# The last token tile's output product: low and high parts in one stationary block

## What was changed

The last tile's high and low parts, 32 columns each, lie side by side as one stationary block of 64 columns. One pass of this block over the high weights gives high x high in PSUM rows 0 to 31 and low x high in rows 32 to 63; the pass of the high part over the low weights adds to rows 0 to 31. Two matmuls stand where three stood, 32 instead of 48 for the tile. ScalarE copies rows 32 to 63 to SBUF, and VectorE, which added the bank to the residual, then adds that copy too.

```diff
--- before.py
+++ after.py
@@ -1797,7 +1797,8 @@
     both = sb("slots_by_expert", [EE, 2, SLOTS])
     by_slot = sb("lists_by_slot", [P, 2, EE])
     lists = sb("list_pairs", [P, 2, 32 + E])
-    m_last = sb("merged_last", [P, KT, 2, LAST_M], F32R)
+    m_last = sb("merged_last", [P, KT, 2 * LAST_M], F32R)
+    low_rows = sb("low_part_rows", [P, BANK])
     pick = sb("pick", [P, 4, E])
     assert sb.at <= g.merge_rest_at + 2 * GROUP * WCH * 4 + 4 * T * 4 + 3 * HALF * 4, sb.at
     raw = g.w_out
@@ -1808,8 +1809,8 @@
      aft, af_act, own, bd, btd, hst0, hst1, gained, slots, issued) = S(
         "rt_o_hi rt_o_lo rt_hin0 rt_hin1 rt_cin rt_prod rt_h2 rt_sq rt_mean rt_root rt_scale rt_hn rt_st0 rt_st1 rt_trn "
         "rt_t_front rt_t_back rt_lmm rt_lg rt_exp rt_aff rt_afft rt_af_act rt_own rt_both rt_both_turned rt_hst0 rt_hst1 rt_gained rt_slots rt_issued")
-    shifted, top_first, top_second, top_last, val_rows, last_kept = S(
-        "rt_shifted rt_top_first rt_top_second rt_top_last rt_val_rows rt_last_kept")
+    shifted, top_first, top_second, top_last, val_rows, last_kept, low_out, low_added = S(
+        "rt_shifted rt_top_first rt_top_second rt_top_last rt_val_rows rt_last_kept rt_low_out rt_low_added")
     hin, st, hst, sgs = [hin0, hin1], [st0, st1], [hst0, hst1], [sg0, sg1]
     pieces = [token_pieces(t0, m, io["x_prompt"][0], io["x_sample"][0], io["meta_tokens"]) for t0, m in TOK_TILES]
     total = [[0, 0]]
@@ -1952,6 +1953,11 @@
             if i >= 2:
                 act.wait_ge(st[i % 2], 16 * (i // 2))
             for b in range(2):
+                if i == NTOK - 1:
+                    act.wait_ge(prod, 2 * i + b + 1)
+                    if b:
+                        act.wait_ge(h2d, 2 * i + 1)
+                    act.activation(low_rows[0:m, :], acc[i % 2][b][m:2 * m, :], ACT.Copy).then_inc(low_out, 1)
                 act.wait_ge(h2d, 2 * i + b + 1)
                 act.activation(hn[i % 2][0:m, b * BANK:(b + 1) * BANK], h[i % 2][0:m, b * BANK:(b + 1) * BANK], ACT.Square,
                                accum_out=ss[0:m, b, i:i + 1]).then_inc(sq, 1)
@@ -2037,8 +2043,14 @@
             if b == 0:
                 dve.wait_ge(hin[i % 2], total[i + 1][i % 2])
             dve.wait_ge(prod, 2 * i + b + 1)
-            nc.vector.tensor_tensor(h[i % 2][0:m, b * BANK:(b + 1) * BANK], acc[i % 2][b][0:m, :],
-                                    h[i % 2][0:m, b * BANK:(b + 1) * BANK], ALU.add).then_inc(h2d, 1)
+            row = h[i % 2][0:m, b * BANK:(b + 1) * BANK]
+            added = nc.vector.tensor_tensor(row, acc[i % 2][b][0:m, :], row, ALU.add)
+            if i == NTOK - 1:
+                added.then_inc(low_added, 1)
+                dve.wait_ge(low_out, b + 1)
+                dve.wait_ge(low_added, b + 1)
+                added = nc.vector.tensor_tensor(row, row, low_rows[0:m, :], ALU.add)
+            added.then_inc(h2d, 1)
 
         def mean_of(i):
             m = TOK_TILES[i][1]
@@ -2199,7 +2211,7 @@
         pool.wait_ge(gd, 2 * KT)
         pool.wait_ge(m_lo, 2 * KT)
         for x, part in enumerate((mhi, mlo)):
-            nc.gpsimd.tensor_copy(m_last[:, :, x, :], part[:, :, LAST_T0:T].bitcast(F32)).then_inc(last_kept, 1)
+            nc.gpsimd.tensor_copy(m_last[:, :, x * LAST_M:(x + 1) * LAST_M], part[:, :, LAST_T0:T].bitcast(F32)).then_inc(last_kept, 1)
         pool.wait_ge(slots, 2)
         pool.wait_ge(trn, NTOK)
         pool.wait_ge(hnd, NTOK)
@@ -2211,6 +2223,17 @@
         nc.gpsimd.memset(g.issue_mark[0:1, :], 0.0).then_inc(issued, 1)
 
     def tensor(pe):
+        def last_tile_step(b, k):
+
+            out, cols = acc[(NTOK - 1) % 2][b], slice(b * BANK, (b + 1) * BANK)
+
+            def high():
+                return nc.tensor.matmul(out[0:LAST_M, :], m_last[:, k, 0:LAST_M], olo[:, k, cols], start=False, stop=False)
+            if k:
+                high()
+            both_parts = nc.tensor.matmul(out[0:2 * LAST_M, :], m_last[:, k, :], ohi[:, k, cols], start=(k == 0), stop=(k == KT - 1))
+            return both_parts if k else high()
+
         def product(i, b, ks=range(KT)):
             t0, m = TOK_TILES[i]
             if i < 2 and b == 0:
@@ -2225,10 +2248,9 @@
                     pe.wait_ge(m_lo, 2 * KT)
                 if i == NTOK - 1:
                     pe.wait_ge(last_kept, 2)
-                    rows = [m_last[:, k, x, :] for x in range(2)]
-                else:
-                    rows = [mhi[:, k, t0:t0 + m], mlo[:, k, t0:t0 + m]]
-                last = three_passes(nc, acc[i % 2][b][0:m, :], rows[0], rows[1],
+                    last = last_tile_step(b, k)
+                    continue
+                last = three_passes(nc, acc[i % 2][b][0:m, :], mhi[:, k, t0:t0 + m], mlo[:, k, t0:t0 + m],
                                     ohi[:, k, b * BANK:(b + 1) * BANK], olo[:, k, b * BANK:(b + 1) * BANK], k == 0, k == KT - 1)
             if ks[-1] == KT - 1:
                 last.then_inc(prod, 1)
```

## The program it belongs to

```python
h = h + merged @ w_out[i]                      # the product that the change touches
h = h + _expert_choice(_rmsnorm(h, norm_ffn_g[i]), w_router[i], ...)

def _expert_choice(hn, w_router, w_gate, w_up, w_down):
    aff = jax.nn.softmax(jnp.matmul(t, w_router), axis=-1)
    g, idx = lax.top_k(aff.T, cap)             # each of 16 experts picks cap tokens of a group
    xe = t[idx]
    hid = jax.nn.silu(xe @ w_gate) * (xe @ w_up)
    ye = (hid @ w_down) * g[..., None]
    out = jnp.zeros_like(t).at[idx].add(ye)
```

## Baseline

| | |
|---|---|
| median of 3 runs | 1871.23 us (1871.07 to 1871.9) |
| the profiled execution | time 1870.5 us, span 1868.7 us |
| TensorE / VectorE / ScalarE busy in the span | 98% / 80% / 63% |
| last tile's output product | about 726.8 to 740.9 us of the span |
| granted TensorE clock, 735 to 741 us | 1.00 |
| granted TensorE clock, 741 to 750 and 750 to 757 us | 0.68 and 0.68 |
| granted TensorE clock, 757 to 765 us | 1.00 |
| 44 identity products before the experts | 749.98 to 757.09 us in the chain of waits |
| first product of an expert | 759.39 us |
| TensorE's waits after 750 us | 1.5 us in all, once, for the first expert's turned rows |

### Profiler output for the unedited kernel

The page is one execution under the profiler, slowest core; times in us unless marked ns, Lnnn a source line. Parts: engine busy times, 40 slices in busy tenths (PEclk is TensorE's granted clock), DMA queues, the critical chain, the costliest instruction groups (busy, mean ns, idle before and its releaser), DMA issues.

```text
span 1868.7 us, 25561 instructions
## 1 busy us (share of the span) xinstructions
PE 1830.8 (98%) x9458; PEld 1445.5 (77%) x9458; DVE 1495.0 (80%) x1515; ACT 1186.1 (63%) x1338; POOL 314.0 (17%) x223
## 2 busy tenths in 40 slices
PE   9999999989998998999999999999999999999997
PEld 8999778879998986777777777777777777777774
DVE  6753566678874526899999999999999999999997
ACT  5235565545552314777777777777777877777776
POOL 3124212245642500000000000110010110010010
PEclk9999999999999999999999999999999999999998
DMA  6343122381117365899999999999999999999995
GB/s 193 119 107 90 41 80 72 98 238 44 54 45 283 117 237 210 290 366 376 378 381 378 374 382 385 377 382 378 374 375 392 376 365 392 374 374 391 378 353 211
DMA packets 240188, 506.02 MB, mean 271 GB/s; under 512 B 22002, under 2 KB 56666, under 8 KB 240058
## 3 DMA queue, kind: packets, MB, share of 16 engines
q1 hardware_dynamic: 229352, 484.05, 71.8%
q0 software_dynamic: 10624, 21.03, 4.6%
q10 hardware_dynamic: 146, 0.07, 0.0%
HBM read 474.12 MB, written 31.28 MB: 270 GB/s over the span
## 4 chain that ended last, share of the span: by engine, by line
PE 65%; DVE 2%; ACT 1%; issue 1%; POOLq 0%; POOL 0%; DVEq 0%; ACTq 0%
PE bank L251 21%; PE bank L250 21%; PE bank L252 21%; PE bank L2484 2%; PE bank L245 1%; PE bank L2260 0%; DVE top_index L2093 0%; DVE w_ring L2685 0%; ACT w_ring L2583 0%; DVE affinity L2094 0%; DVE top_values L2092 0%; PE bank L2246 0%; ACT we_hi L2544 0%; DVE ffn_normed L2061 0%; DVE we_lo L2620 0%
## 5 line engine op out<-in xcount | busy, mean ns | idle before, releaser
L2620 DVE TENSOR_TENSOR we_lo<-w_ring,we_hi 128x2048 fp32r<-128x2048 f32 x382 | 864.8, 2288 | 69.2 <-ACT we_hi L2544 64.6
L2544 ACT ACTIVATE we_hi<-w_ring 128x2048 fp32r<-128x2048 f32 x380 | 724.4, 1914 | 97.2 <-PE bank L252 97.0
L250 PE MATMUL bank<-we_hi,gathered_turned_hi 128*100 128x512 f32 x1024 | 403.8, 394 | 1.5 <-DVE gathered_turned_lo L2624 1.5
L251 PE MATMUL bank<-we_lo,gathered_turned_hi 128*100 128x512 f32 x1024 | 403.6, 394 | 0.0
L252 PE MATMUL bank<-we_hi,gathered_turned_lo 128*100 128x512 f32 x1024 | 400.8, 391 | 0.0
L250 PEld LDWEIGHTS bank<-we_hi,gathered_turned_hi 128*100 128x100 f32 x1024 | 168.4, 164 | 67.6 <-issue 1.7
L252 PEld LDWEIGHTS bank<-we_hi,gathered_turned_lo 128*100 128x100 f32 x1024 | 168.3, 164 | 66.8
L251 PEld LDWEIGHTS bank<-we_lo,gathered_turned_hi 128*100 128x100 f32 x1024 | 168.1, 164 | 63.8
L250 PE MATMUL bank<-we_hi,hidden_turned_hi 128*100 128x512 f32 x512 | 203.7, 398 | 0.0
L251 PE MATMUL bank<-we_lo,hidden_turned_hi 128*100 128x512 f32 x512 | 201.6, 394 | 0.0
L252 PE MATMUL bank<-we_hi,hidden_turned_lo 128*100 128x512 f32 x512 | 201.2, 393 | 0.0
(11 more groups left out here) (351 smaller groups left out, 2666.8 us busy)
## 6 DMA issues: line engine op xcount, KB each, us to landing
w_ring<-in_w_exp_gate SPq DMA_DIRECT2D x64, 2048.0 KB, 13.9
w_ring<-in_w_exp_up SPq DMA_DIRECT2D x64, 2048.0 KB, 13.6
w_ring<-in_w_exp_down SPq DMA_DIRECT2D x64, 2048.0 KB, 15.2
w_raw<-in_w_in SPq DMA_DIRECT2D x68, 256.0 KB, 4.2
gate_rows<-gate_sig SPq DMA_DIRECT2D x16, 400.0 KB, 2.6
sig_pair<-gate_rows SPq DMA_DIRECT2D x8, 800.0 KB, 5.6
hy_conv_rows<-u_conv SPq DMA_DIRECT2D x12, 400.5 KB, 3.7
w_out<-in_w_out SPq DMA_DIRECT2D x8, 512.0 KB, 8.7
```

The lines of the kernel that those rows point to most:

```text
L250: nc.tensor.matmul(out, whi, xhi, start=first, stop=False)
L251: nc.tensor.matmul(out, whi, xlo, start=False, stop=False)
L2544: act.activation(whi[(2 * k + half) % 4][:, :], ring[k % RING][:, half * HC:(half + 1) * HC], ACT.Copy).then_inc(w_hi, 1)
L2620: nc.vector.tensor_tensor(wlo[u][:, :], ring[k % RING][:, half * HC:(half + 1) * HC], whi[u][:, :].bitcast(F32), ALU.subtract).then_inc(w_ ...
```

## Forecast, written ahead of the run

The prediction took VectorE, not TensorE, to bound the kernel where the change acts. Bank 0's +1.3 us and bank 1's +0.95 us sum to +2.2 us: 1871.2 + 2.2 = 1873.4 us, range 1871.6 to 1876.2 us.

## Measured

Run time stayed within half a per cent, up by 0.15%.

The changed kernel takes 1874.47 us in the median (1872.6 to 1876.05, 20 runs), the kernel before 1871.39 us beside it (1870.37 to 1873.82, 20 runs). The ratio is 1.0015, with a 95% interval of 1.0009 to 1.0021, or 1.7 to 3.9 us more. That is slightly slower, in the median by less than 0.2%.

The account below looks back on a forecast made before the run.

Parts of the forecast that it names:

- TensorE's saving: Last tile's matmuls: 8 of 24 fewer per bank free 3.7 us of TensorE in all, none reaching the end.
- The size on the chain: Last tile's two banks on VectorE's chain: ScalarE's low-row copy and second addition add 1.3 us, then 0.95 us; sum 2.2 us.
- All of it stays: From VectorE through slot lists and gather to the expert products, TensorE never kept waiting: the whole 2.2 us reaches the end.
- The rival told ahead of time: At the 44 idle products: TensorE idles earlier, low clock covers all, 9.7 us, +2.6 us more, 1876.0 us; slower 0.15.

## Looking back

### Why the prediction came true, and what its sum left out

**The cause.** The change makes the kernel slower because ScalarE's copy of the low rows (the low x high half of the result, which lies on its own partitions) and VectorE's second addition lie on VectorE's chain to the experts' token lists, while the 16 matmuls saved lie beside it. In the trace the lists come 2.18 us later, counted from the memset with which VectorE starts the stage. With the copy and the second addition taken out (and the low x high part missing from the result) and the two matmuls left, the lists are back within 0.02 us, and the time is 1872.06 us beside 1871.81 us for the kernel before (ratio 1.0001, 0.9992 to 1.0011). The two were only taken out together, so their shares come from the traces and not from times.

**TensorE's saving is worth nothing here: right.** The prediction sized it at 3.7 us and put it off the path. Two matmuls instead of three for each of the 8 steps of input channels, without the copy and the second addition, gave no gain. With a third matmul a step added to the changed kernel (low part x low weights) it took 1874.47 us, within 0.6 us of the changed kernel's 1874.47 and 1873.93 us. VectorE had waited only 0.49 us for bank 0, and its next round waited for ScalarE anyway; for bank 1 it did not wait for TensorE at all. In the changed kernel the saving turns up as a wait of TensorE: 4.61 us for the residual rows.

**The size on the chain: right.** The prediction had VectorE's chain wait for ScalarE's copy and then do a second addition in each of the last tile's two banks. For bank 0 a delay of 1.3 us was predicted and 1.21 was measured, for bank 1 another 0.95 and 0.97. The parts were right too: 0.59 us for ScalarE's copy, which started only behind the affinity copy (bank 0) and the list copy (bank 1), and 0.68 us for the addition from SBUF, the same as for the one from PSUM. The Trainium skill, page "VectorE: DVE Perf Modes", section "The perf-mode tier table (the rule you actually need)", has float32 `tensor_tensor` at the same 1x rate from SBUF and from PSUM; by that rule, the trace agrees: 0.68 and 0.68 us.

**"All of it stays" and nothing is added: too short for the profiled execution, open for the median.** The prediction let the 2.2 us run through to the end, for 1873.4 us. Measured are 1874.47 us, 3.1 us above the kernel before, but with the 2.2 us inside the interval of 1.7 to 3.9; a second set of 11 runs gave 1873.93 beside 1871.81 us, 2.1 us more. The step at which the trace leaves the sum is the one from the lists to the experts' products. The prediction had it run through the gather; in the kernel before it ran through the 44 identity products, 7.11 us of the chain of waits, and only in the changed kernel through the gather, 5.32 us. As both start behind the lists, the delay passed on all the same. The first expert product came 2.38 us later, 0.2 us more than the lists: from the gather's issue to the transposes of its rows it took 5.36 instead of 5.16 us. Over all seven traces that was 5.14 to 5.46 us, the most in the kernel without copy and second addition, so it does not go with late lists. And in the trace of the changed kernel the granted TensorE clock fell to 0.50 (1.2 GHz) at these first products for 3.4 us, which cost another 1.5 us. In all the trace shows 3.89 us up to the first transposes of the hidden rows; the remaining 1.26 us of the 5.1 us between the two spans arose ahead of the change, in code that is the same.

**The rival told ahead of time: wrong place.** In it TensorE falls idle earlier, and the low clock covers all 44 identity products and stretches them to 9.7 us. The clock did fall earlier, 90.30 instead of 93.27 us from the stage's memset. But the products took 6.49 us, less than the 7.32 before, as the clock came back 3.3 us after TensorE's restart with the turning of the lists, instead of 5.0; the low clock came once more behind them. The Trainium skill, page "TensorE: Matmul & The Clock Gate", section "Part 1: The HAM clock gate (the "warmup" mystery)", states that the gate's judging interval runs freely and isn't reset by the kernel. The unequal 3.3 and 5.0 us are in line with that, but no run here shows the interval itself.

**What stays open.** The second low stretch was in three of three profiles in which the lists came 2.2 us late and the 44 identity products stood ahead of the transposes, where TensorE then waited 0.90 to 1.09 us for the gather (one of the three had 48 matmuls in the last tile, as many as the kernel before). It was in none of the three where the lists were on time, one of them, with 36 identity products, with a gap of 0.64 us, and not in the one with late lists and 52 identity products, which had no such gap. What comes together here can't be told apart: in the four traces with late lists the clock was back 2.8 to 3.3 us after TensorE's restart, in the other three 5.0 to 5.3 us. The median with 52 identity products (1873.83 us) is still that of the changed kernel (1873.93 us) beside it, though its longest execution took 1874.35 us and the changed kernel's 1875.64; and the three profiled executions with the stretch took 1875.65, 1875.45 and 1874.55 us, each above the median of its kernel. So neither what brings the stretch nor its share in the median is settled. The 1.5 us are read from single executions and can't be added to the medians.

### What to carry to other kernels

Before removing work from the busiest engine, read in its stage who waits for it: an engine that is 98% busy over the span gave up 3.7 us here without effect, while of the 2.5 us of work added for two banks (0.59 us of copy and 0.68 us of addition each) on the chain that the experts wait for, 2.18 us came through. When a change splits a result over partitions, price the joining, which includes the place of the copy behind the other instructions of its engine: the copy took 0.59 us, yet it made VectorE wait 1.39 us. And compare two traces from an anchor right ahead of the change, since 1.26 us of the raw difference here came from elsewhere.

### What was not expected of the hardware

- The granted clock fell a second time, 1.00 to 0.50 for 3.4 us, after TensorE had run 6.49 us of identity products and waited 0.90 and 1.52 us. The gaps in the kernel with fewer identity products, 0.64 and 1.55 us, left it at 1.00.
- A matmul with 64 stationary columns took the same 0.22 to 0.23 us from start to start as one with 32.
- The variation between executions of one kernel (1870.37 to 1873.82 us before) is as large as the effect; of the 5.1 us between the two profiled spans 1.26 arose in the first 13 us and near 410 us, and 1.5 at the first expert products, where the clock was low.
